# Hybrid decoder step on one core: the hand-over to the up-projection and the order of GpSimd's steps are rearranged

## The chip, the core and the metric

One core of a Trainium2 chip runs one launch of the whole step. The metric is the device time of the launch in microseconds (us), lower is better. TensorE does the matmuls, VectorE (DVE), ScalarE (ACT) and GpSimd (POOL) the rest, SyncE (SP) issues most of the transfers. Transfers issued by SyncE run on a hardware queue (q1 in the profile), those issued by GpSimd on a software queue (q0).

## What is computed

One layer of a decoder with two groups side by side: stick-breaking attention and an RG-LRU, then a convolutional feed-forward network. There are 512 prompt rows and 8 x 8 sample rows, 576 columns in the transposed layout that the kernel uses, and everything is float32. The part around the change:

```python
mix = jnp.concatenate([attn.astype(x.dtype), lru], axis=-1) @ w_out      # 2048 x 2048
x = x + gt1 * mix
hn2 = _rmsnorm(x, g_norm2) * (1.0 + sc2) + sh2
u = hn2 @ w_up                                                           # 2048 x 12288
uc, ffn_conv_new = _causal_dwconv(u, ffn_conv_prev, w_ffn_conv, b_ffn_conv)
ug, uv = jnp.split(uc, 2, axis=-1)
x = x + gt2 * ((jax.nn.gelu(ug) * uv) @ w_down)
```

## The kernel before

Each engine runs a program of its own, and semaphores order them. A float32 weight block of 128 x 1024 (raw) is split into two reduced-precision halves: ScalarE copies it to w_hi, VectorE subtracts and writes w_lo. TensorE multiplies w_hi by the high and low part of the activations and w_lo by the high part.

*The output projection* (out, lines L1037, L1467, L2015) makes 16 blocks of x. VectorE adds gate and residual (gated) and counts x2_ready. ScalarE squares each block, TensorE sums the squares (sum2) into two banks, and ScalarE turns them into the scale rs2. Beside the products TensorE works out the modulation rows that are still missing (ada_chunk); turn_mod transposes six of them with twelve small matmuls, and take_mod on VectorE adds the bias. s2 is 1 + sc2 times the norm's weight and comes from the modulation rows.

*The hand-over.* The 512-row norm and shift are applied in eight steps k: scaled (VectorE), shifted (ScalarE), parts_lo, parts_sums, sums_lo (VectorE, L2063 to L2081). The up-projection uses a scheme of seven products in place of eight for each pair of weight tiles, so besides the four plain quarters it needs sums of them, of the activations (parts_sums) as of the weights (up_sum). x3_ready counts the finished steps, and tile 0 of the up-projection starts with four products that follow it step by step. In the same stretch TensorE transposes the saved states of the convolution (L1071) and the new LRU states (L1074); ScalarE and VectorE copy the results to cv and crl, and GpSimd stores crl with six transfers and waits for them (L2412 to L2418).

*The up-projection* runs over 48 tiles j. Operand i of tile j is one of seven weight blocks; weight() names its buffer. The high and low parts sit in four slots in turn. SyncE loads five blocks a tile (load_tile, L590) and stores the gated result g of the tile before (store_g, L615). Operand 3 is a difference held in bx, made by an accumulating transfer on top of a plain one: add_term (L2391, issue L2396) waits for the plain load and for the accumulating load before, and adds the second block. VectorE's up_sum for operand 2 reads bx too, so it waits for that landing:

```python
                    loaded(dve, j, jj, 3 if i == 2 else 4)
                    out, term = w, bx[jj % 2] if i == 2 else raw[2]
                dve.tensor_tensor(out[:], term[:], w[:], ALU.add).then_inc(sem("sums_made"), 1)
```

In a step j VectorE (up_tile, L2155) goes through: last_gate of tile j-1, low 3, taps of the gate, low 4, taps of the value (both of tile j-1), sum 6, low 5, the product of gate and value, two partial sums, low 6, then for tile j+1 sum 1, low 0, sum 2, low 1, the value's first half of tile j (L2198), low 2. GpSimd (states, L2432) does, in this order: add_term(j+1), save of the convolution's last columns of tile j-1 (waits for the taps), put_states of tile j (both copy small pieces).

## Time and profile before

| | |
|---|---|
| median of three runs | 3053.43 us (3049.04 to 3053.83) |
| profiled execution, its own time | 3053.83 us |
| its span, first to last instruction | 3052.3 us |
| granted clock of TensorE, mean | 0.982 |
| TensorE busy | 2918.9 us, 96% of the span |
| VectorE busy | 1681.8 us, 55% |
| ScalarE busy | 1198.0 us, 39% |
| GpSimd busy | 366.7 us, 12% |
| up-projection, first to last matmul | 1313.5 to 2411.8 us |

Busy time is the time in which an engine executes; the rest is waiting or issue. A timeline row has start and duration in us, engine, line, operation, tiles written and read, and in brackets how long the engine was idle before it and what released it. A windows row has the stretch, its length, the busy us of TensorE, its weight loads, VectorE, ScalarE and GpSimd, each with its count of instructions, then the granted clock of TensorE as a share of full speed, the busy share of the DMA engines and GB/s. A queue row has packets, MB and share of the engines' time. A DMA row has size and us from issue to landing.

### The profile page before, as it was taken

To read this page: it belongs to the slowest core of one execution; us is meant where nothing else is said; L and a number is where in the kernel's file an instruction comes from. 1 tells how busy PE (TensorE), PEld (TensorE's weight loads), DVE (VectorE), ACT (ScalarE), POOL (GpSimd) and SP (SyncE) were. 2 spreads that over 40 slices of the span, in tenths; PEclk is the share of its full clock that TensorE was granted. 3 is DMA by queue.
4 is the path that set the end of the run, shared out by engine and by line. 5 is a ranking of instruction groups with operands and counts; after the bars stand their busy time and mean duration, and the time that the engine had idled before them with its cause. 6 is when DMAs were issued, how large, how long until landed. Compare 5 with 4: busy or idle time off the path is not lost.

```text
span 3052.3 us, 61178 instructions
## 1 busy us (share of the span) xinstructions
PE 2918.9 (96%) x24166; PEld 2749.0 (90%) x24166; DVE 1681.8 (55%) x2650; ACT 1198.0 (39%) x1457; POOL 366.7 (12%) x593
## 2 busy tenths in 40 slices
PE   6799999989999899959999999999999999999999
PEld 2499999868887799959999999999999999999999
DVE  0433333344454422288787887878788655555553
ACT  1444444444445311164444444444444422222222
POOL 0000000011221100002222222222222100000000
PEclk9799999999999999979999999999999999999999
DMA  9965555456767677626666666666666643333323
GB/s 338 329 177 157 153 158 148 139 159 191 230 199 220 191 208 204 170 64 164 159 145 164 145 160 156 157 157 145 163 144 161 198 118 103 105 105 106 106 83 105
DMA packets 708677, 494.87 MB, mean 162 GB/s; under 512 B 16089, under 2 KB 655951, under 8 KB 707293
## 3 DMA queue, kind: packets, MB, share of 16 engines
q1 hardware_dynamic: 634550, 378.56, 42.6%
q0 software_dynamic: 73824, 109.32, 15.3%
q10 hardware_dynamic: 144, 4.72, 0.4%
q8 instruction: 118, 1.93, 0.3%
q14 instruction: 41, 0.34, 0.0%
HBM read 458.47 MB, written 34.06 MB: 161 GB/s over the span
## 4 chain that ended last, share of the span: by engine, by line
PE 86%; DVE 5%; ACT 3%; DMA 3%; issue 1%; SPq 0%; POOL 0%; ACTq 0%; DVEq 0%; POOLq 0%
PE ps L704 40%; PE ps L1082 34%; PE ps L717 2%; DMA wide<-in_w_ada_dram 2%; PE ps L891 1%; PE ps L906 1%; PE ps L778 1%; PE ps L796 1%; PE ps L725 1%; PE ps L939 1%; ACT w_hi L1183 1%; PE ps L750 1%; PE ps L827 1%; PE ps L895 1%; PE ps L806 1%
## 5 line engine op out<-in xcount | busy, mean ns | idle before, releaser
L1082 PE MATMUL ps<-ops,w_hi 128*128 128x288 f32 x4608 | 921.8, 296 | 4.6 <-DVE w_lo L2002 4.6
L1082 PEld LDWEIGHTS ps<-ops,w_hi 128*128 128x128 f32 x4608 | 742.6, 189 | 5.1 <-DVE w_lo L2002 5.1
L1636 DVE TENSOR_TENSOR w_lo<-raw,w_hi 128x1024 fp32r<-128x1024 f32 x240 | 294.0, 1225 | 702.2 <-ACT w_hi L1183 701.1
L1082 PE MATMUL ps<-ops,w_lo 128*128 128x288 f32 x2304 | 679.7, 295 | 0.0
L1183 ACT ACTIVATE w_hi<-raw 128x1024 fp32r<-128x1024 f32 x240 | 253.7, 1057 | 747.8 <-PE ps L704 719.6
L704 PE MATMUL ps<-gs,w_hi 128*128 128x288 f32 x3072 | 536.4, 297 | 6.2 <-DVE gs L2152 3.9
L704 PEld LDWEIGHTS ps<-gs,w_hi 128*128 128x128 f32 x3072 | 454.6, 190 | 6.7 <-issue 4.1
L1082 PEld LDWEIGHTS ps<-ops,w_lo 128*128 128x128 f32 x2304 | 437.8, 190 | 0.0
L704 PE MATMUL ps<-act_hi,w_hi 128*128 128x288 f32 x1792 | 408.6, 310 | 22.1 <-DVE act_lo L1697 13.5
L704 PE MATMUL ps<-act_hi,w_lo 128*128 128x288 f32 x1792 | 387.1, 298 | 0.0
L704 PE MATMUL ps<-act_lo,w_hi 128*128 128x288 f32 x1792 | 386.1, 297 | 0.0
L704 PEld LDWEIGHTS ps<-act_hi,w_hi 128*128 128x128 f32 x1792 | 289.3, 191 | 49.3 <-issue 29.6
L704 PE MATMUL ps<-gs,w_lo 128*128 128x288 f32 x1536 | 329.9, 297 | 0.0
L704 PEld LDWEIGHTS ps<-act_lo,w_hi 128*128 128x128 f32 x1792 | 291.4, 191 | 0.0
L704 PEld LDWEIGHTS ps<-act_hi,w_lo 128*128 128x128 f32 x1792 | 291.4, 191 | 0.0
L1465 ACT ACTIVATE w_hi<-ax 128x1024 fp32r<-128x1024 f32 x144 | 152.9, 1062 | 266.3 <-PE ps L1082 252.3
L704 PEld LDWEIGHTS ps<-gs,w_lo 128*128 128x128 f32 x1536 | 248.6, 189 | 0.0
L2002 DVE TENSOR_TENSOR w_lo<-raw,w_hi 128x1024 fp32r<-128x1024 f32 x168 | 205.5, 1223 | 62.7 <-ACT w_hi L1465 62.7
L1465 ACT ACTIVATE w_hi<-raw 128x1024 fp32r<-128x1024 f32 x168 | 177.3, 1056 | 115.3 <-PE ps L1082 115.1
L2002 DVE TENSOR_TENSOR w_lo<-ax,w_hi 128x1024 fp32r<-128x1024 f32 x144 | 175.6, 1220 | 32.2 <-ACT w_hi L1465 32.2
L1082 PE MATMUL ps<-op,w_hi 128*128 128x288 f32 x768 | 157.5, 299 | 29.0 <-DVE ops L2080 29.0
L2123 DVE SCALAR_TENSOR_TENSOR uc<-up,vec,uc 128x592 f32<-128x592 f32 x192 | 159.7, 832 | 14.1 <-DVE uc L2123 9.2
(338 smaller groups left out, 3188.4 us busy)
## 6 DMA issues: line engine op xcount, KB each, us to landing
raw<-in_w_up_dram SPq DMA_DIRECT2D x168, 512.0 KB, 4.4
raw<-in_w_down_dram SPq DMA_DIRECT2D x128, 384.0 KB, 3.3
raw<-in_w_in_dram SPq DMA_DIRECT2D x80, 512.0 KB, 4.7
ada_q<-in_w_ada_dram SPq DMA_DIRECT2D x80, 512.0 KB, 5.6
wide<-in_w_ada_dram SPq DMA_DIRECT2D x32, 1024.0 KB, 11.2
page<-in_cache_k_dram POOLq DMA_DIRECT2D x64, 512.0 KB, 4.6
page<-in_cache_v_dram POOLq DMA_DIRECT2D x64, 512.0 KB, 4.4
ada_o<-in_w_ada_dram SPq DMA_DIRECT2D x48, 512.0 KB, 5.5
```

Source lines behind the costliest of these rows:

```text
L704: mm = pe.matmul(out[:, h, :], w[s][:, kk, :], x[:, row, h * HALF:(h + 1) * HALF], start=first and kk == kks[0] and w is w_hi and x is hi, ...
L717: mm = pe.matmul(ps[32 * j:32 * j + CW, bank, R0:R0 + P], cs[:, h * KB + kk, :], ring[:, slot, kk, :], start=False, stop=h == 1 and kk >= ...
L725: mm = pe.matmul(ps[:, bank, 448 + CB * j:448 + CB * (j + 1)], rows[:, j, :], sel[:], start=True, stop=True)
L750: mm = pe.matmul(ps[:, 1 + h, 0:HALF], neg_ones[:], sq[:, k % 2, h * HALF:(h + 1) * HALF], start=first, stop=last)
L778: mm = pe.matmul(ps[32 * j:32 * j + CW, bank, :], cs[:, WK * q + j, :], wide[:, (b + 4) % WIDE, j, :], start=q == 0, stop=q == 3, skip_gro ...
L796: pe.matmul(ps[:, b, c:c + QW[j]], kf[:, j * P:(j + 1) * P], qf[:, j * P:SEQ], start=True, stop=True)
L1082: mm = pe.matmul(ps[:, bank, 0:HALF], w[slot][:, kk, :], moving(i, kk, low), start=i not in ADDED and kk == 0 and w is w_hi and not low, s ...
L1183: act.activation(w_hi[s][:], raw[s][:], ACT.Copy).then_inc(hi_done, 1)
L1465: act.activation(w_hi[n % SLOTS if isinstance(n, int) else (7 * jj + i) % SLOTS][:], weight(j, jj, i)[:], ACT.Copy) \
L1636: dve.tensor_tensor(w_lo[s][:], raw[s][:], w_hi[s][:].bitcast(F32), ALU.subtract).then_inc(lo_done, 1)
L2002: dve.tensor_tensor(w_lo[slot][:], weight(j, jj, i)[:], w_hi[slot][:].bitcast(F32), ALU.subtract).then_inc(lo_done, 1)
L2123: dve.scalar_tensor_tensor(uc[which][:], up[which][:, w:w + SEQ + NB * 10], col, uc[which][:], ALU.mult, ALU.add).then_inc(done, 1)
```

## The change

Three things. In the hand-over, the sum for operand 1 and the low parts 0 and 1 of the first tile, until now made while VectorE waits for the last output product, and s2, until now made in the third quarter of the output projection, are made after the last output block; take_mod for the last modulation rows is moved ahead of them, the copies to crl come before the eight steps and not after them, and low 2 and 3 go together ahead of the wait for rs2. ScalarE copies the high part of operand 1 after rs2. On TensorE the transposes go to other banks and wait for the modulation rows, and the wait for the copies to crl moves from tile 1 ahead of tile 0. In the steady stage, GpSimd's step issues the accumulating load of tile j+1 at its end instead of its beginning.

```diff
@@ -1066,12 +1066,12 @@
 
             pe.wait_ge(sem("ffn_state_loaded"), 16)
             pe.wait_ge(sem("x2_ready"), KT)
-            pe.wait_ge(sem("rs2_ready"), 1)
+            pe.wait_ge(sem("mod_taken"), 20)
             for t in range(12):
-                mm = pe.transpose(ps[:, (7, 6, 3)[t // 4], (t % 4) * P:(t % 4 + 1) * P], str_[:, t, :], ident[:])
+                mm = pe.transpose(ps[:, (7, 4, 3)[t // 4], (t % 4) * P:(t % 4 + 1) * P], str_[:, t, :], ident[:])
             mm.then_inc(sem("ffn_state_turned"), 1)
             for t, n in ((0, P), (1, P), (2, 32)):
-                mm = pe.transpose(ps[0:n, 5, t * P:(t + 1) * P], lnew[:, t * P:t * P + n], ident[:])
+                mm = pe.transpose(ps[0:n, 2, t * P:(t + 1) * P], lnew[:, t * P:t * P + n], ident[:])
             mm.then_inc(sem("lnew_turned"), 1)
 
 
@@ -1090,9 +1090,6 @@
                 if not (isinstance(j, int) and j < 2):
                     pe.wait_ge(sem("c11_made"), again("c11_made", j - 1))
                     pe.wait_ge(sem("c12_made"), again("c12_made", j - 1))
-                if isinstance(j, int) and j == 1:
-                    pe.wait_ge(sem("lnew_taken"), 2)
-                    pe.wait_ge(sem("mod_taken"), 20)
                 if begin:
                     for i in range(4):
                         pe.wait_ge(lo_done, operand(j, i) + 1)
@@ -1162,6 +1159,7 @@
             cvf = cv[:].rearrange("p r m -> p (r m)")
 
             pe.wait_ge(sem("cv_taken"), 3)
+            pe.wait_ge(sem("lnew_taken"), 2)
             tiles_by_4(pe, up_tiles)
             pe.wait_ge(sem("c11_made"), again("c11_made", NFF - 1))
             pe.wait_ge(sem("c12_made"), again("c12_made", NFF - 1))
@@ -1472,7 +1470,6 @@
                         hi(u, 2 * j + 5)
                     if (i, j) == (3, 3):
                         up_hi(0, 0, 0)
-                        up_hi(0, 0, 1)
                     act.wait_ge(sem("x2_ready"), 4 * i + (j + 1))
                     wait(act, sem("sq2_used"), 4 * i + (j - 1))
                     act.activation(sq2[:, j % 2, :], X[:, bass.ds(4 * i + j, 1), :].rearrange("p a n -> p (a n)"), ACT.Square) \
@@ -1483,12 +1480,12 @@
             act.activation(flat2(rs2[:]), ps[:, 5:7, 0:HALF], ACT.Ln, bias=eps[:], scale=-1.0 / D).then_inc(sem("rs2_ready"), 1)
             act.wait_ge(sem("rs2_ready"), 1)
             act.activation(rs2[:], rs2[:], ACT.Exp, scale=-0.5).then_inc(sem("rs2_ready"), 1)
-            for i in range(2, 4):
+            for i in range(1, 4):
                 up_hi(0, 0, i)
             act.wait_ge(sem("ffn_state_turned"), 1)
             for q in range(3):
                 act.activation(cv[:].rearrange("p r m -> p (r m)")[:, 2 * NM + 512 * q:2 * NM + 512 * (q + 1)],
-                               ps[:, (7, 6, 3)[q], :], ACT.Copy).then_inc(sem("cv_taken"), 1)
+                               ps[:, (7, 4, 3)[q], :], ACT.Copy).then_inc(sem("cv_taken"), 1)
             act.wait_ge(sem("x2_saved"), 16 * KT)
             mtk = mt2[:, 0, :].rearrange("p (k n) -> p k n", n=SAMP)
 
@@ -1996,22 +1993,6 @@
                                          ALU.mult, ALU.add)
                 return dve.tensor_tensor, (tile_[:, SEQ:T].rearrange("p (b t) -> p b t", t=NS), t, base_s, ALU.add)
 
-            def up_lo(j, jj, i):
-                dve.wait_ge(hi_done, operand(j, i) + 1)
-                slot = (7 * jj + i) % SLOTS
-                dve.tensor_tensor(w_lo[slot][:], weight(j, jj, i)[:], w_hi[slot][:].bitcast(F32), ALU.subtract).then_inc(lo_done, 1)
-
-            def up_sum(j, jj, i):
-
-                w = ax[jj % 2]
-                if i == 1:
-                    loaded(dve, j, jj, 0)
-                    dve.wait_ge(s_raw[1], 16 * (B_FFN // SLOTS) + 16 * j + 16)
-                    out, term = raw[1], raw[1]
-                else:
-                    loaded(dve, j, jj, 3 if i == 2 else 4)
-                    out, term = w, bx[jj % 2] if i == 2 else raw[2]
-                dve.tensor_tensor(out[:], term[:], w[:], ALU.add).then_inc(sem("sums_made"), 1)
             def out(i):
                 u = turn(B_OUT, i, 8)
                 for j in range(4):
@@ -2022,15 +2003,6 @@
                         lo(u, k + 5)
                     if j == 0 and i:
                         take_mod(6, M_OUT - 6 + 6 * i, 4, 15 + i)
-                    if (i, j) == (2, 1):
-                        dve.wait_ge(sem("mod_taken"), 17)
-                        dve.scalar_tensor_tensor(s2[:], mod[:, 64:64 + KT, :], 1.0,
-                                                 vec[:, V_G2:V_G2 + KT].unsqueeze(2).to_broadcast([P, KT, CB]),
-                                                 ALU.add, ALU.mult).then_inc(sem("s2_ready"), 1)
-                    if (i, j) == (3, 3):
-                        up_sum(0, 0, 1)
-                        up_lo(0, 0, 0)
-                        up_lo(0, 0, 1)
                     dve.wait_ge(blk_used, u[0] + (k + 2))
                     dve.wait_ge(sem("ada_used"), 2 * (5 * NH + 6 * i + n + c))
                     b0 = 2 * (j % 2)
@@ -2048,10 +2020,38 @@
                     dve.wait_ge(sem("gated_part"), 4 * i + (j + 1))
                     f(*a).then_inc(sem("x2_ready"), 1)
             turns(dve, 4, out, 4)
+            take_mod(6, M_OUT + 18, 4, 19)
+
+            def up_lo(j, jj, i):
+                dve.wait_ge(hi_done, operand(j, i) + 1)
+                slot = (7 * jj + i) % SLOTS
+                dve.tensor_tensor(w_lo[slot][:], weight(j, jj, i)[:], w_hi[slot][:].bitcast(F32), ALU.subtract).then_inc(lo_done, 1)
+
+            def up_sum(j, jj, i):
+
+                w = ax[jj % 2]
+                if i == 1:
+                    loaded(dve, j, jj, 0)
+                    dve.wait_ge(s_raw[1], 16 * (B_FFN // SLOTS) + 16 * j + 16)
+                    out, term = raw[1], raw[1]
+                else:
+                    loaded(dve, j, jj, 3 if i == 2 else 4)
+                    out, term = w, bx[jj % 2] if i == 2 else raw[2]
+                dve.tensor_tensor(out[:], term[:], w[:], ALU.add).then_inc(sem("sums_made"), 1)
+            up_sum(0, 0, 1)
+            up_lo(0, 0, 0)
+            up_sum(0, 0, 2)
+            up_lo(0, 0, 1)
+            dve.wait_ge(sem("lnew_turned"), 1)
+            dve.tensor_copy(crl[:, 0:256], ps[:, 2, 0:256]).then_inc(sem("lnew_taken"), 1)
+            dve.tensor_copy(crl[0:32, 256:384], ps[0:32, 2, 256:384]).then_inc(sem("lnew_taken"), 1)
 
             dve.wait_ge(sem("x2_ready"), KT)
-            dve.wait_ge(sem("s2_ready"), 1)
+            dve.wait_ge(sem("mod_taken"), 20)
+            dve.wait_ge(blk_used, B_FFN)
             ch.open()
+            ch.link(dve.scalar_tensor_tensor(s2[:], mod[:, 64:64 + KT, :], 1.0,
+                                             vec[:, V_G2:V_G2 + KT].unsqueeze(2).to_broadcast([P, KT, CB]), ALU.add, ALU.mult))
 
             def scaled(k):
                 if k >= 3:
@@ -2083,17 +2083,15 @@
             s4 = mt2[:, 0, :].rearrange("p (k b t) -> p k b t", b=NB, t=NS)
             ch.link(dve.tensor_tensor(s4, X[:, :, SEQ:T].rearrange("p k (b t) -> p k b t", t=NS),
                                       s2[:, :, 0:NB].unsqueeze(3).to_broadcast(k4), ALU.mult))
-            up_sum(0, 0, 2)
+            up_lo(0, 0, 2)
+            up_lo(0, 0, 3)
             dve.wait_ge(sem("rs2_ready"), 2)
             scaled(0)
             s3 = mt2[:, 0, :].rearrange("p (k n) -> p k n", n=SAMP)
             ch.link(dve.tensor_tensor(s3, s3, rs2[:, SEQ:T].unsqueeze(1).to_broadcast([P, KT, SAMP]), ALU.mult))
             dve.tensor_tensor(s4, s4, mod[:, 48:48 + KT, 0:NB].unsqueeze(3).to_broadcast(k4), ALU.add).then_inc(sem("hs2_ready"), 1)
             dve.wait_ge(sem("hs2_ready"), 1)
-            up_lo(0, 0, 2)
             scaled(1)
-            take_mod(6, M_OUT + 18, 4, 19)
-            up_lo(0, 0, 3)
             dve.wait_ge(sem("x2_saved"), 16 * KT)
             for k in range(KB):
                 parts_lo(k)
@@ -2104,9 +2102,6 @@
                     scaled(k + 2)
             sums_lo(KB - 1)
             ch.close()
-            dve.wait_ge(sem("lnew_turned"), 1)
-            dve.tensor_copy(crl[:, 0:256], ps[:, 5, 0:256]).then_inc(sem("lnew_taken"), 1)
-            dve.tensor_copy(crl[0:32, 256:384], ps[0:32, 5, 256:384]).then_inc(sem("lnew_taken"), 1)
 
             dve.wait_ge(sem("x3_ready"), KB)
             for w in range(2):
@@ -2432,12 +2427,12 @@
             def states(q):
                 for jj in range(4):
                     j = 4 * q + jj
-                    if not (isinstance(j, int) and j == NFF - 1):
-                        add_term(j + 1, (jj + 1) % 4)
                     if not (isinstance(j, int) and j == 0):
                         save(0, j - 1, sem("gate_conv"))
                         save(1, j - 1, sem("value_conv"))
                     put_states(j)
+                    if not (isinstance(j, int) and j == NFF - 1):
+                        add_term(j + 1, (jj + 1) % 4)
             pool.wait_ge(sem("cv_taken"), 3)
             pool.wait_ge(sem("x3_ready"), KB)
             tiles_by_4(pool, states)
```

## Rows read from the trace of the kernel before

**Rows 1.** The page: busy time of TensorE, and the chain by engine.
```profile
PE 2918.9 (96%) x24166; PEld 2749.0 (90%) x24166; DVE 1681.8 (55%) x2650; ACT 1198.0 (39%) x1457; POOL 366.7 (12%) x593
...
PE 86%; DVE 5%; ACT 3%; DMA 3%; issue 1%; SPq 0%; POOL 0%; ACTq 0%; DVEq 0%; POOLq 0%
```

**Rows 2.** Waits, 1315 to 2440 us: us in total, times, longest.
```profile
PE ps L1082 <- DVE w_lo L2002: 4.6, 2, 3.1
```

**Rows 3.** Timeline of VectorE, s2 and the hand-over: start us, us.
```profile
1200.88 0.32 DVE L2027 SCALAR_TENSOR_TENSOR s<-mod,vec 128x160 f32<-128x160 f32 x1
...
1299.33 1.41 DVE L2060 SCALAR_TENSOR_TENSOR ht<-X,s,rs 128x512 f32<-128x512 f32 x2 [2.30 <-ACT rs L1485]
...
1306.90 0.45 DVE L2066 TENSOR_TENSOR op<-ht,op 128x288 fp32r<-128x288 f32 x1
...
1347.41 1.36 DVE L2080 TENSOR_TENSOR ops<-ht,ops 128x1152 fp32r<-128x1152 f32 x1 [1.23 <-ACT ops L1511]
```

**Rows 4.** Timeline of TensorE: hand-over, and the longest stand.
```profile
1296.36 1.40 PE L725 MATMUL ps<-sel,mod_rows_o 128*128 128x10 f32 x12
...
1368.24 0.85 PE L1082 MATMUL ps<-ops,w_hi 128*128 128x288 f32 x2 [3.08 <-DVE w_lo L2002]
```

**Rows 5.** Timeline of VectorE in tile 1, its late step.
```profile
1365.83 1.23 DVE L2014 TENSOR_TENSOR ax<-bx,ax 128x1024 f32<-128x1024 f32 x1 [6.70 <-DMA bx<-in_w_up_dram]
1366.97 1.22 DVE L2002 TENSOR_TENSOR w_lo<-raw,w_hi 128x1024 fp32r<-128x1024 f32 x1
```

**Rows 6.** Timeline of VectorE in a regular tile.
```profile
1827.28 1.22 DVE L2014 TENSOR_TENSOR ax<-raw,ax 128x1024 f32<-128x1024 f32 x1
...
1830.73 0.46 DVE L2198 TENSOR_TENSOR up<-ps,vsum 128x288 f32<-128x288 f32 x1 [0.47 <-PE ps L1082]
...
1849.52 1.22 DVE L2014 TENSOR_TENSOR ax<-bx,ax 128x1024 f32<-128x1024 f32 x1
```

**Rows 7.** Timeline of GpSimd, tile 1 and the same regular tile.
```profile
1357.76 1.67 POOL L2396 DMA_DIRECT2D bx<-in_w_up_dram  x1 [4.98 <-DMA out_dram<-crl]
...
1366.32 1.56 POOL L2396 DMA_DIRECT2D raw<-in_w_up_dram  x1 [6.54 <-DMA bx<-in_w_up_dram]
...
1378.32 0.82 POOL L2423 COPY up<-cv 128x16 f32<-128x16 f32 x2
...
1830.81 1.56 POOL L2396 DMA_DIRECT2D bx<-in_w_up_dram  x1 [8.51 <-DMA bx<-in_w_up_dram]
...
1843.83 0.82 POOL L2423 COPY up<-cv 128x16 f32 x2
```

**Rows 8.** Timeline of SyncE's queue at both places.
```profile
1368.22 0.37 SPq L598 DMA_DIRECT2D raw<-in_w_up_dram  x1
...
1844.08 1.00 SPq L598 DMA_DIRECT2D raw<-in_w_up_dram  x2
1845.33 0.97 SPq L618 DMA_DIRECT2D g_save<-gp  x1
1846.65 0.37 SPq L598 DMA_DIRECT2D raw<-in_w_up_dram  x1
```

**Rows 9.** The accumulating loads, line L2396, 1400 to 2380 us.
```profile
DMA to landing us min/median/max: 7.7/8.5/9.9
```

**Rows 10.** Two windows; DMA queues at 1368.5 to 1371.5 and 1831.5 to 1835.
```profile
1368.50:1371.50 3.00, 3.00 (x13) 3.00 (x14) 2.66 (x5) 2.91 (x5) 0.00 (x0) 0.50 1.15 138
...
1845.00:1851.50 6.50, 6.50 (x51) 6.50 (x51) 5.73 (x8) 2.42 (x3) 0.00 (x0) 1.00 0.96 286
...
q0 software_dynamic: 811, 0.42, 115.4%
...
q1 hardware_dynamic: 1825, 0.92, 92.5%
q0 software_dynamic: 6, 0.00, 0.7%
...
bx<-in_w_up_dram POOLq DMA_DIRECT2D x1, 512.0 KB, 8.5
```

## The prediction

> **What bounds the kernel now.** The page comes first: TensorE is busy nearly all of the span and the chain that ended last runs through its products [rows 1]. So an edit on another engine counts only where TensorE waits for that engine. The waits of the up-projection stage come next: in some 1,100 us it waited 4.6 us for a low part of a weight, in two stands, 3.1 the longest [rows 2]. Everything else there is hidden behind the products. Then the timelines: the hand-over from output projection to up-projection, and one late and one regular up tile, on VectorE, TensorE, GpSimd and SyncE [rows 3 to 8]. Last the DMA rows, for the one transfer that the change moves by most of a tile [rows 9, 10].
>
> In the hand-over VectorE is the bound. From 1299.3 us (rs2 arrives) it works to 1348.8, where the last of the eight operand blocks is done, with a gap of 1.23 us only before the last [rows 3], and TensorE waits for each block. In the regular stage the same step returns every 22.24 us (1827.28, 1849.52) [rows 6]: seven products of 3.18 us, so TensorE sets the pace and VectorE has slack.
>
> **Edit 1, the hand-over.** Four pieces leave the gap in which VectorE waited for the last output product, or the time before rs2, and now stand behind it: the sum for operand 1, low parts 0 and 1, and the forming of s2. Besides, the last modulation rows (take_mod) are now waited for first. They exist once TensorE's twelve small products end, 1296.36 + 1.40 = 1297.8 [rows 4]. From there it runs nine operations of 128x1024 (sum 1, low 0, sum 2, low 1, s4, low 2, low 3, two on mt2) at their spacing of 1.14 us (1365.83 to 1366.97) [rows 5], 10.3; scaled(0) and scaled(1), 1.41 each; s2, 0.32 [rows 3]; take_mod and two copies of the LRU states, small pieces of 64 to 256 columns that I put at 0.7 together by the s2 row; and some 0.3 for waits on its own results. Sum 14.4, so the first parts_lo starts near 1312.3, where it now starts at 1306.90 [rows 3]: 5.4 us later. ScalarE's first block then comes about as late, so I carry 5.5. The eight blocks last 41.9 us as before (1306.90 to 1348.77), so the stage's operands are complete near 1354.3.
>
> Against that stands a gain behind it. Now GpSimd stores the LRU states after the blocks, waits for these stores, and only then issues the accumulating load of tile 1 at 1357.76; VectorE needs it and gets it at 1365.83, and TensorE stood 3.08 us until 1368.24 [rows 4, 5, 7]. After that stand the granted clock was 0.50 (that is 1.2 GHz, not 2.4), and 13 matmuls took 3.0 us [rows 10], where 13 of a regular tile's 168 take 1.7: 1.3 us. With the stores done earlier the load is issued when its plain partner has landed, about 1359.2, and lands near 1367; low part 1 follows 2.4 us after the sum starts, 1369.3. TensorE, 5.5 us later than now, comes there at 1365.15 + 5.5 = 1370.65: no stand. Net: 5.5 - 3.1 - 1.3 = 1.1 us slower. If the weight loads issued beside it go first, two of them in 4 us (below), it lands near 1371 and costs up to 3 more. The bank changes (7, 4, 3 and 2 for 7, 6, 3 and 5) and the later waits on lnew_taken cost nothing: the 15 transposes lie in TensorE's wait for the blocks; without it they would be 1.8 us.
>
> **Edit 2, the order on GpSimd, 47 times.** Now a step issues the accumulating load of tile j+1, saves the states of tile j-1, puts those of j. After, the load comes last. In the regular stage the load is issued at 1830.81, its landing is 8.5 us later, 1839.3, which is also the median of all (7.7 to 9.9) [rows 7, 9, 10], and VectorE's sum 2 wants it at 1849.52: 10 us of slack [rows 6]. After, it waits for the value taps on VectorE, for save and for put, which end at 1843.83 + 0.82 = 1844.65 [rows 7]. It is issued 13.8 us later, lands near 1853.2 with the same 8.5, and sum 2 is late by 3.6 us.
>
> Does that reach TensorE? Not at first. Its product 5 of a tile ends at 1830.70 (VectorE was waiting for it and starts at 1830.73); products 6 and, of the next tile, 0 follow, so the one that needs low part 1 starts at 1830.70 + 2 x 3.18 = 1837.05. Run late, this low part is done 2.36 us after sum 2 starts (1365.83 to 1368.19) [rows 5, 6], so the sum may start at 1834.7, 7.4 us late. But the steps now close a ring: sum 2 of a tile, the taps of the tile before, save and put, the load of the next tile, its sum 2. Sum 2 to the end of put is 17.4 us at the regular pace (1827.28 to 1844.65), with VectorE waiting for TensorE in between [rows 6, 7]; late, as in tile 1, with all that it needs already there, it is 1365.83 to 1379.14, 13.3 us [rows 5, 7]. Ring time is thus 13.3 + the issue lag + the landing. Lag and landing together may be 22.24 - 13.3 = 8.9 us; each us above is lost in every tile once the slack is gone. The lag is 0 (registers worked out while a copy runs) to 0.5 (VectorE woke to a landing at 1365.83, GpSimd's next issue followed at 1366.32) [rows 5, 7].
>
> Now the landing. At 1844.65 the load meets a burst that it does not meet now: two weight loads from 1844.08, the store of g at 1845.33, another load at 1846.65 [rows 8], moving from 1845.0 to 1851.5 at 286 GB/s, 1.86 MB together [rows 10]. How the two queues share is to be read from today's meetings. With two hardware loads ahead (1831.5 to 1835.0) the software queue moved 6 packets against 1,825; its load, issued at 1830.81, landed at 1839.3, 4.3 us after them [rows 7]. In the other order (1368.5 to 1371.5) the software queue had all 811 packets, and a hardware load issued at 1368.22 came afterwards [rows 8, 10]. So they are served about in order of arrival. The two weight loads (1.05 MB; 0.92 MB took 3.5 us) keep the engines until 1849.0; the store of g, 128x576 floats or 0.29 MB, until 1850.1; its issue ends at 1846.3, the load's own, 1.56 us long, at 1846.2. If the load goes ahead of g it lands at 1849.0 + 4.3 = 1853.3, 8.7 us after 1844.65; behind g at 1854.4, 9.8 after, or 10.3 if the full lag of 0.5 comes on top. The trace does not show this meeting; I take 9.5, nearer to "behind g": the two issues end together, and some lag is likely to put the load second on most engines. Ring 22.8, 0.6 us a tile. Tile 1's sum starts near 1367, tile 2's at 1389.8, and 1370.65 + 22.24 - 2.36 = 1390.5 is allowed there: 0.7 us of slack are left and 45 tiles follow, 45 x 0.6 - 0.7 = 26.3 us.
>
> **A rule beside the rows.** In both meetings one queue moved next to nothing while the other moved [rows 10]. The Trainium skill, "DMA: Bandwidth & Descriptors", section "Queues, rings and completion order", states that each DMA engine alternates between the queues that it has work for, packet by packet. The sum by the rows is 26 us; by even sharing it is that of the sharing rival below, 58 us.
>
> **Sum.** The profiled execution took 3053.83 us (span 3052.3), 0.4 above the median 3053.43 of three. 3053.8 + 1.1 + 26.3 = 3081. Bounds of the ring: below 8.9 nothing, at 10.3 1.4 us a tile, 62 us.
>
> **Rivals.**
> - *No change*: the load goes ahead of g and lands within 8.9 us. For it: 8.5 is the usual landing and the bound is only 0.4 above. Against it: the burst is longer than the one it meets now. Then 3053.8 + 1.1 = 3055. This is the case on the other side; what decides is whether lag and landing stay below 8.9 us.
> - *Shared engines*: the load's data can start 2.2 us after issue (1366.32 to 1368.5), 1847.1; it takes 4.3 us alone (1835.0 to 1839.3); if half of the engines' time is its own for the 3.5 us in which it moves, it lands at 1847.1 + 4.3 + 3.5 = 1854.9, 10.3 after 1844.65. Ring 23.6, 1.3 us a tile, 45 x 1.3 - 0.7 = 58 us: 3113. Against it: no such sharing in rows 10.
> - *The hardware queue drains first*: then the load waits for the last load of the burst too, 1851.5 + 4.3 = 1855.8, 11.2 after. Ring 24.5, 2.2 us a tile, 98 us: 3153. Against it: a hardware load stood behind the software one at 1368.5.
> - *Only the gain at the start*: the 5.4 us of edit 1 are partly hidden by the waits that TensorE has in the blocks anyway, and only the 3.1 + 1.3 us remain: 3049. Against it: VectorE, not TensorE, paces the blocks, with its only long gap before the last [rows 3].
>
> **How the numbers follow.** A difference under 0.2% (6 us) can't be told from none. Forecast 0.41 (3065 to 3108), no change 0.27, sharing 0.14, drained 0.11, gain at the start 0.04 (4 us, so "same"), others 0.03, taken as faster. Slower: 0.41 + 0.14 + 0.11, less 0.01 that falls under 6 us, 0.65; same 0.27 + 0.04 + 0.01 = 0.32; faster 0.03. The range, 3051 to 3125, reaches from no change over the sharing rival, and leaves out the drained case and tails. 3081 is the forecast's own.
>
> **What would show it.** Edit 1: first parts_lo near 1312, last block near 1354, no stand at tile 1, the load of tile 1 issued near 1359. Edit 2: the accumulating load issued right behind put in each tile; its landing median near 9.2; VectorE's sum 2 waiting for it (longest 4 us or more); tiles of 22.8 us; TensorE standing 0.6 us a tile for low part 1 at an unchanged clock. I am wrong if landings stay near 8.5 and tiles at 22.24, or if landings go beyond 10.3.

## The result and the profile after

The changed kernel takes 3139.61 us (median of four executions, 3138.90 to 3140.74), the kernel before 3052.56 beside it (3049.04 to 3053.83): ratio 1.0287, 95% interval 1.0270 to 1.0305, 87 us slower. The forecast of 3081 had the sign and the ring that makes the loss, but the size lies outside its range, whose upper end was 3125. The profiled execution took 3148.14 us, with a span of 3146.6; sums over rows below are made against it, that is against 94.3 us more than the profiled execution before.

The page of the kernel after, TensorE's busy time and the chain, beside [rows 1]:

```profile
PE 2946.0 (94%) x24166; PEld 2765.5 (88%) x24166; DVE 1661.2 (53%) x2650; ACT 1192.9 (38%) x1457; POOL 431.7 (14%) x593
...
PE 51%; DMA 18%; DVE 14%; issue 7%; ACT 5%; POOL 3%; DVEq 1%; POOLq 0%; ACTq 0%; SPq 0%
```

TensorE is still busy for 94% of the span, but the chain tells that it no longer decides alone: DMA went from 3% to 18% of it, VectorE from 5% to 14%. By line the accumulating load has 16% (8% under each of the two names, bx and raw, that the profile gives to its pair of buffers), the low parts (w_lo) 4%, the taps (uc, L2118) 4%, GpSimd's save and put (cv, up) 1% each. These are the links of the ring that the prediction describes.

The waits of the kernel after, 1315 to 2540 us (us in total, times, longest), beside the one row of [rows 2]:

```profile
DVE ax L2040 <- DMA bx<-in_w_up_dram: 138.1, 24, 6.8
DVE ax L2040 <- DMA raw<-in_w_up_dram: 134.8, 23, 8.0
...
PE ps L1082 <- DVE w_lo L2028: 64.2, 41, 2.7
```

VectorE's sum 2 waits for the accumulating load in all 47 tiles, 5.8 us each, and TensorE stands 41 times for a low part, 64.2 us in total where it was 4.6.

**The hand-over after.** VectorE's timeline (start, us), beside [rows 3]:

```profile
1298.72 0.22 DVE L1638 TENSOR_TENSOR mod<-ps,vec 128x60 f32<-128x60 f32 x1 [3.28 <-PE ps L725]
...
1303.93 0.30 DVE L2053 SCALAR_TENSOR_TENSOR s<-mod,vec 128x160 f32<-128x160 f32 x1
...
1313.19 0.46 DVE L2066 TENSOR_TENSOR op<-ht,op 128x288 fp32r<-128x288 f32 x1
...
1353.72 1.36 DVE L2080 TENSOR_TENSOR ops<-ht,ops 128x1152 fp32r<-128x1152 f32 x1 [1.23 <-ACT ops L1508]
...
1369.19 1.23 DVE L2040 TENSOR_TENSOR ax<-bx,ax 128x1024 f32<-128x1024 f32 x1 [3.77 <-DMA bx<-in_w_up_dram]
```

This execution came to the hand-over 0.9 us later than the one before (its last output block at 1295.22 us and not 1294.30). Taken off, the first parts_lo starts at 1312.3, which is the forecast number, and the last block is done at 1354.2 (1354.3 was forecast). take_mod and the forming of s2, in the order that the edit gives them, are the rows at 1298.72 and 1303.93.

TensorE came later than these numbers say. The first row is its first product of tile 2 in the kernel before, the second the same product after, then TensorE's pace behind its stand at 1358.51 (shown below):

```profile
1388.91 0.43 PE L1082 MATMUL ps<-op,w_hi 128*128 128x288 f32 x2
...
1392.63 0.43 PE L1082 MATMUL ps<-op,w_hi 128*128 128x288 f32 x2
...
1358.50:1363.50 5.00, 4.99 (x21) 4.99 (x22) 4.96 (x8) 2.00 (x2) 1.67 (x1) 0.50 0.98 242
```

Counted from the last output block, TensorE is 2.8 us later at tile 2 than before (97.41 beside 94.61), where the forecast for this edit was 1.1. There is no stand at tile 1, as forecast. But behind the short stand ahead of 1358.51, which the kernel before has too (1.49 us, at 1352.19, and there the granted clock stayed 1.00), the clock was 0.50 for 5 us.

**The ring after.** GpSimd's timeline in tile 1 and in two regular tiles, beside [rows 7]:

```profile
1359.74 1.67 POOL L2391 DMA_DIRECT2D bx<-in_w_up_dram  x1 [4.13 <-DMA bx<-in_w_up_dram]
...
1382.45 1.56 POOL L2391 DMA_DIRECT2D raw<-in_w_up_dram  x1
...
1918.84 0.82 POOL L2418 COPY up<-cv 128x16 f32 x2
1919.60 1.54 POOL L2391 DMA_DIRECT2D raw<-in_w_up_dram  x1
...
1943.93 1.54 POOL L2391 DMA_DIRECT2D bx<-in_w_up_dram  x1
```

VectorE's in the same tiles, beside [rows 5, 6]:

```profile
1905.82 1.23 DVE L2040 TENSOR_TENSOR ax<-bx,ax 128x1024 f32<-128x1024 f32 x1 [5.74 <-DMA bx<-in_w_up_dram]
...
1910.74 1.23 DVE L2028 TENSOR_TENSOR w_lo<-bx,w_hi 128x1024 fp32r<-128x1024 f32 x1 [0.62 <-ACT w_hi L1463]
...
1912.87 0.84 DVE L2118 SCALAR_TENSOR_TENSOR uc<-up,vec,uc 128x592 f32<-128x592 f32 x1 [0.16 <-DVE uc L2118]
...
1930.17 1.23 DVE L2040 TENSOR_TENSOR ax<-raw,ax 128x1024 f32<-128x1024 f32 x1 [5.88 <-DMA raw<-in_w_up_dram]
```

The step is 24.33 us from issue to issue here; over the steady stage it is 24.28 (this kind of issue 22 times from 1454.5 to 2474.1, every second tile: 1019.6 / 42), where it was 22.24. Sum 2 to the next issue takes 13.78 (1905.82 to 1919.60), the issue to the next sum 2 10.57. In tile 1 the first part took 13.26 (1369.19 to 1382.45), as forecast. In the regular tile it is 0.5 longer: VectorE waits 0.62 us for a high part of ScalarE, where it was 0.33 in tile 1, and loses 0.1 at each of the two pairs of taps (0.16 between the first two). The issue comes with the end of the second put copy: the lag is nothing.

The accumulating loads of the kernel after, 1420 to 2480 us (count and first and last start; us from issue to landing), beside [rows 9]:

```profile
L2391 POOL DMA_DIRECT2D bx<-in_w_up_dram x22: 1535/1547/1557, 1454.5 to 2474.1; - x22
...
DMA to landing us min/median/max: 9.8/10.4/12.7
```

SyncE's queue around the issue of 1919.60, beside [rows 8]:

```profile
1919.08 1.00 SPq L598 DMA_DIRECT2D raw<-in_w_up_dram  x2
1920.33 0.94 SPq L618 DMA_DIRECT2D g_save<-gp  x1
1922.04 0.38 SPq L598 DMA_DIRECT2D bx<-in_w_up_dram  x1
```

And what each queue moved (packets, MB, share of the engines' time) in three stretches, 1920.0 to 1923.5, 1923.5 to 1926.5 and 1926.5 to 1929.5 us, beside the queue rows of [rows 10]:

```profile
q1 hardware_dynamic: 1771, 0.90, 90.3%
q0 software_dynamic: 1, 0.00, 0.1%
...
q0 software_dynamic: 611, 0.31, 82.4%
q1 hardware_dynamic: 465, 0.43, 48.1%
...
q1 hardware_dynamic: 901, 0.48, 63.7%
q0 software_dynamic: 423, 0.21, 54.7%
```

This is the meeting that the trace before did not show. While the two weight loads move, the software queue moves one packet: the accumulating load starts 3.9 us after its issue, as "in order of arrival" has it. Some 2.2 us of this it needs with nothing in its way too (in e8 below it is issued at 1926.15 and moves its first packets behind 1928.3), so the company costs it 1.7. And once started it does not have the engines to itself. The store of g and the load of bx, both issued after it, run beside it, and its 512 KB take until 1929.5, 6.0 us from the first packet, where 4.3 us from the end of the weight loads to the landing had been forecast. Half a microsecond from this stretch, 1927.0 to 1927.5:

```profile
q0 software_dynamic: 99, 0.05, 79.2%
q1 hardware_dynamic: 96, 0.06, 52.3%
```

The rule that each engine alternates between its queues packet by packet (the Trainium skill, "DMA: Bandwidth & Descriptors", "Queues, rings and completion order") agrees with the trace here, 99 packets beside 96. It does not agree with 1922.0 to 1923.5, where by e8's 2.2 us the software load could have started, and it moved 1 packet beside 979.

TensorE's clock and busy time of the kernel after, in the steady stage, behind the stand before 1908.24 and behind the one before 1932.58 (columns as in [rows 10]):

```profile
1430.00:2380.00 950.00, 895.32 (x6574) 886.52 (x6573) 684.50 (x902) 392.54 (x469) 243.81 (x276) 0.98 0.60 142
...
1909.50:1912.50 3.00, 3.00 (x25) 3.00 (x24) 2.38 (x5) 3.00 (x5) 0.00 (x0) 1.00 1.01 288
...
1934.50:1936.00 1.50, 1.50 (x8) 1.50 (x7) 0.93 (x1) 1.50 (x3) 0.00 (x0) 0.50 1.08 322
```

The stands themselves, TensorE's timeline of the same kernel, beside [rows 4]:

```profile
1358.51 0.85 PE L1082 MATMUL ps<-ops,w_hi 128*128 128x288 f32 x2 [1.38 <-DVE w_lo L2028]
...
1908.24 0.53 PE L1082 MATMUL ps<-ops,w_hi 128*128 128x288 f32 x2 [1.70 <-DVE w_lo L2028]
...
1932.58 0.53 PE L1082 MATMUL ps<-ops,w_hi 128*128 128x288 f32 x2 [1.80 <-DVE w_lo L2028]
```

Behind the stand before 1908.24 the granted clock stayed 1.00 (2.4 GHz); behind the one before 1932.58 it fell to 0.50 (1.2 GHz) for some 3.5 us. In the stage TensorE stood for 54.7 of 950 us. The 39.1 tiles that fit in it (950 / 24.28) are 870.2 us of work at full clock (39.1 x 22.24) and took 895.3: by this estimate 25 us went into the low clock. By the timeline they are not an addition to the loss: between sum 2 and the next issue VectorE has no wait for TensorE, and this part takes 13.78 us in the tile at full clock (1905.82 to 1919.60) and 13.76 in the one with the low clock (1930.17 to 1943.93). So the ring sets the pace whether TensorE stands or works slowly in the time that is over. No run tested that by itself.

### The profile page after: what moved, and what is told of

Same layout as the page of the kernel before. It is cut to its first block, busy times and chain, and to the rows that moved or that the text cites. A ratio compares the mean times of both kernels' runs of the same rounds, so it can differ in the third digit from the quotient of the medians.

```text
span 3146.6 us, 61176 instructions
## 1 busy us (share of the span) xinstructions
PE 2946.0 (94%) x24166; PEld 2765.5 (88%) x24166; DVE 1661.2 (53%) x2650; ACT 1192.9 (38%) x1457; POOL 431.7 (14%) x593
## 4 chain that ended last, share of the span: by engine, by line
PE 51%; DMA 18%; DVE 14%; issue 7%; ACT 5%; POOL 3%; DVEq 1%; POOLq 0%; ACTq 0%; SPq 0%
PE ps L704 39%; DMA bx<-in_w_up_dram 8%; DMA raw<-in_w_up_dram 8%; DVE w_lo L2028 4%; DVE uc L2118 4%; PE ps L717 2%; DMA wide<-in_w_ada_dram 1%; ACT w_hi L1463 1%; POOL up L2418 1%; POOL cv L2425 1%; PE ps L891 1%; PE ps L778 1%; PE ps L906 1%; PE ps L725 1%; PE ps L796 1%
## 5 line engine op out<-in xcount | busy, mean ns | idle before, releaser
L1082 PE MATMUL ps<-ops,w_hi 128*128 128x288 f32 x4608 | 940.5, 300 | 64.3 <-DVE w_lo L2028 64.2
L1082 PEld LDWEIGHTS ps<-ops,w_hi 128*128 128x128 f32 x4608 | 753.7, 192 | 74.8 <-DVE w_lo L2028 74.7
L1082 PE MATMUL ps<-ops,w_lo 128*128 128x288 f32 x2304 | 687.2, 298 | 0.0
L1082 PEld LDWEIGHTS ps<-ops,w_lo 128*128 128x128 f32 x2304 | 444.6, 193 | 0.0
L2424 POOL COPY cv<-up 128x2 f32 (+1 forms) x96 | 98.2, 1023 | 868.7 <-DVE uc L2118 868.7
```

The costliest lines, as they stand in the source:

```text
L1082: mm = pe.matmul(ps[:, bank, 0:HALF], w[slot][:, kk, :], moving(i, kk, low), start=i not in ADDED and kk == 0 and w is w_hi and not low, s ...
L2424: pool.tensor_copy(cv[:, 0:2, m], up[which][:, SEQ:SEQ + 2].unsqueeze(2)).then_inc(sem("cv_saved"), 1)
```

## The experiments

All ratios are to the kernel before, run on the same chip in the same stretch (3050.67, 3050.19 and 3051.26 us in the three groups, 3052.56 for the kernel after). First all of them in one table, in order of the landing; the ring is the mean distance of the loads' issues, and "TensorE for w_lo" is that wait's total from 1315 to 2540 us.

| kernel | in the way of the accumulating load | landing, median | ring | TensorE for w_lo | median us | ratio (95%) |
|---|---|---|---|---|---|---|
| e8 | nothing; the weight loads wait for it | 6.5 | 22.24 | 1.8 | 3050.07 | 1.0008 (0.9995 to 1.0021) |
| e9, both edits | as e8 | 6.5 | 22.24 | 1.5 | 3051.90 | 1.0007 (0.9991 to 1.0023) |
| e4 | nothing; issued between the saves | 6.6 | 22.22 | 1.1 | 3051.96 | 1.0015 (0.9997 to 1.0033) |
| e6 | two weight loads ahead | 8.2 | 22.24 | 3.6 | 3051.38 | 1.0006 (0.9996 to 1.0016) |
| before | two hardware loads ahead, at another time of the tile | 8.5 [rows 9] | 22.24 | 4.6 | | 1 |
| e5 | weight loads ahead, store of g behind | 9.0 | 22.79 | 14.4 | 3077.21 | 1.0096 (1.0074 to 1.0117) |
| e1 | weight loads ahead, g and bx behind | 10.2 | 24.09 | 66.7 | 3134.57 | 1.0269 (1.0234 to 1.0303) |
| after | the same, with edit 1 | 10.4 | 24.28 | 64.2 | 3139.61 | 1.0287 (1.0270 to 1.0305) |
| e3 | the same, issued 0.8 us earlier | 11.1 | 24.27 | 66.1 | 3139.97 | 1.0298 (1.0268 to 1.0328) |

Of e2 and e7 (other edits) the text tells below.

**e1, the order alone.** The kernel before with edit 2 and nothing of edit 1:

```diff
-                    if not (isinstance(j, int) and j == NFF - 1):
-                        add_term(j + 1, (jj + 1) % 4)
                     if not (isinstance(j, int) and j == 0):
                         save(0, j - 1, sem("gate_conv"))
                         save(1, j - 1, sem("value_conv"))
                     put_states(j)
+                    if not (isinstance(j, int) and j == NFF - 1):
+                        add_term(j + 1, (jj + 1) % 4)
```

> The kernel before with edit 2 alone: GpSimd issues the accumulating load at the end of its step. Theory A (the ring: sum 2, taps, save and put, load, next sum 2) says that this edit holds the whole loss: a tile takes 24.3 us in place of 22.24 and the time is 3137 to 3141 us. Theory B (the late hand-over of edit 1 puts the stage behind and it never catches up) says 3053 to 3060. Theory C (both needed) says something between, 3070 to 3120.

The loads of e1, 1420 to 2400 us, and TensorE's wait, from 1315 us:

```profile
DMA to landing us min/median/max: 9.6/10.2/11.9
```

```profile
PE ps L1082 <- DVE w_lo L2002: 66.7, 43, 3.0
```

3134.57 us, a little under the 3137 expected, 1.0269: the order alone makes 84 of the 87 us.

**e2, the hand-over alone.** The kernel after with the two lines of the diff above moved back:

> The changed kernel with GpSimd's old order, so edit 1 alone. Theory A: 3053 to 3055 us, 1 to 2 us more than before; the eight blocks end about 5.5 us later, tile 1 has no long stand of TensorE for a low part. Theory B: near 3140. Theory C: between.

Measured 3055.57 us, ratio 1.0023 (1.0006 to 1.0039). TensorE's waits of e2 from 1315 us:

```profile
PE ps L1082 <- DVE ops L2080: 33.5, 8, 18.9
...
PE ps L1082 <- DVE w_lo L2028: 1.4, 2, 0.8
```

In the kernel before, over a stretch from 1200 us, the first of these is 29.0 and the second 4.6: 4.5 us more ahead of the blocks, 3.2 less behind them, the trade that was forecast, and from the last output block to the last product of the up-projection the stage is 2.0 us longer (1291.47 to 2411.0 beside 1294.30 to 2411.8). The forecast for this edit was 1.1. e9 below has the same hand-over at 1.0007 (0.9991 to 1.0023). The two intervals, 2 to 12 us and -3 to 7 us, have 2 to 7 in common, and by the times the price can't be told closer. By the traces it is 2.0 us here, 2.8 in the kernel after, and 0.5 in e9 (last output block at 1297.12, first product of tile 2 at 1392.28). In e9 the granted clock stayed 1.00 behind TensorE's last short stand of the hand-over, in the kernel after it was 0.50 for 5 us.

**e3, the load ahead of put.** As e1, but add_term is called after the two saves and before put_states:

```diff
                         save(1, j - 1, sem("value_conv"))
+                    if not (isinstance(j, int) and j == NFF - 1):
+                        add_term(j + 1, (jj + 1) % 4)
                     put_states(j)
```

> As the order edit alone, but the load is issued after the two saves and before put, 0.8 us earlier in the ring. If the landing counts from the issue (10.4 us, a fixed price), each tile is 0.8 us shorter: 36 us less than the order edit alone, near 3102. If the start of its data is set by the two weight loads in front, which SyncE issues at the same moment as before, the landing grows by as much and 10 us or less are saved: 3128 to 3138.

GpSimd's timeline of e3 in a regular tile, and the landing of its loads:

```profile
1913.24 1.54 POOL L2396 DMA_DIRECT2D raw<-in_w_up_dram  x1
1914.13 2.04 POOL L2423 COPY up<-cv 128x16 f32 x2
```

```profile
DMA to landing us min/median/max: 10.6/11.1/12.3
```

3139.97 us, so nothing is won: the engines' part is 0.8 us shorter and the landing 0.9 longer than in e1. Over this distance it is not the issue on GpSimd that dates the landing, but the two weight loads, which are issued when they were. The put copies show a side price: run beside the load's issue they take 2.04 us and not 0.82.

**e4, the load between the saves.** As e1, but add_term between the save of the gate and that of the value:

```diff
+                    if not (isinstance(j, int) and j == 0):
+                        save(0, j - 1, sem("gate_conv"))
                     if not (isinstance(j, int) and j == NFF - 1):
                         add_term(j + 1, (jj + 1) % 4)
                     if not (isinstance(j, int) and j == 0):
-                        save(0, j - 1, sem("gate_conv"))
                         save(1, j - 1, sem("value_conv"))
```

> The load is issued after the save of the gate and before that of the value, so nearly a third of a tile before the end of put. Theory A: its landing (8 to 9 us) ends before sum 2 wants it, the ring is below 22.24 us and nothing is lost: 3051 to 3056. A theory in which it is the place behind the taps as such, GpSimd's copies beside a busy VectorE, that costs: near 3137.

The loads of e4, 1420 to 2400 us:

```profile
DMA to landing us min/median/max: 6.3/6.6/7.5
```

No loss, and a landing of 6.6 us where 8 to 9 were expected. The load still waits for taps of VectorE, so a ring is there as well; but it leaves before SyncE's burst (issued at 1902.80, the burst from 1907.50) and has next to nothing beside it. (That it comes earlier too, ahead of the value taps, mixes two causes. The next three keep its place and change only what SyncE issues.)

**e5, e6, e8: who is in the way.** All three have the order of e1. In e5 SyncE issues the load of bx behind that of ax:

```diff
-                if twin:
-                    held(lo_done, twin[0])
-                one(bx[jj % 2], sem(f"w21_loaded{jj % 2}"), 0, value)
...
                 one(ax[jj % 2], sem(f"w11_loaded{jj % 2}"), 0, gate)
+                if twin:
+                    held(lo_done, twin[0])
+                one(bx[jj % 2], sem(f"w21_loaded{jj % 2}"), 0, value)
```

> The order edit alone (3134.57 us before this run, ring 24.1 to 24.3 us, landing 10.2) with one more change: SyncE issues the next tile's load of bx only behind its load of ax, so that it no longer runs beside the accumulating load; the two weight loads ahead of it and the store of g stay. Theory 'followers stretch the load' (first in is served first, but once the accumulating load runs it shares the engines with what was issued after it): one of two followers gone, so the landing falls by 0.8 to 1.6 us, the ring to 22.7 to 23.4, time 3074 to 3105. Rival 'only the two weight loads ahead set it': landing and time as with the order edit, 3135 within 6.

In e6 the store of g stands behind it as well, so that nothing is issued behind the accumulating load while it runs:

```diff
-            def load_tile(j, jj):
+            def load_tile(j, jj, stored=None):
...
                 one(bx[jj % 2], sem(f"w21_loaded{jj % 2}"), 0, value)
+                if stored is not None and not (isinstance(stored, int) and stored < 0):
+                    store_g(stored)
...
-                        load_tile(j + 1, (jj + 1) % 4)
-                    if not (isinstance(j, int) and j == 0):
-                        store_g(j - 1)
+                        load_tile(j + 1, (jj + 1) % 4, j - 2)
+                    else:
+                        store_g(j - 2)
```

> As the run before it, and the store of g is issued behind the next tile's loads of raw, ax and bx as well, so that nothing is issued behind the accumulating load while it runs; only the two weight loads stand ahead of it. Theory 'followers stretch the load': landing 8.3 to 8.5 us (3.9 behind the weight loads and about 4.4 to 4.6 of its own), ring at most 22.2, time 3051 to 3080. Rival 'only the two weight loads ahead set it': 3135 within 6. Second rival, the load is slow by itself behind any traffic (some 6.6 us from its first packet): landing 10 to 10.5, 3120 to 3140.

In e8 only the two weight loads are held, and with them all that SyncE issues behind them:

```diff
                 held(lo_done, free[1])
+                if not begin:
+                    held(sem("term_added"), 16 * j + 16)
                 one(raw[2], s_raw[2], 1, gate)
```

> The order edit alone, and SyncE holds the two weight loads of a tile (raw, halves 3 and 4), with the store of g and the load of bx behind them, until that tile's accumulating load has landed, so that it has the engines to itself. Theory (landing in the ring decides, the engines' part of 13.5 to 13.8 us is unchanged): landing 6.3 to 7.0 as in the run with the load between the saves, ring 20.0 to 20.8, which is under the 21.1 us that TensorE needs for a tile, so 3051 to 3060 if the two weight loads, now some 2 us later against their use, still arrive in time, and up to 3090 if they don't. Rival (the load is slow because of where it stands among GpSimd's copies, not because of traffic): landing above 9 and 3120 or more.

The loads of e5, from 1420 us:

```profile
DMA to landing us min/median/max: 8.5/9.0/9.9
```

VectorE's sum 2 in a tile of e5:

```profile
1909.95 1.23 DVE L2014 TENSOR_TENSOR ax<-bx,ax 128x1024 f32<-128x1024 f32 x1 [4.44 <-DMA bx<-in_w_up_dram]
```

The loads of e6 and then those of e8, the same stretch:

```profile
DMA to landing us min/median/max: 7.8/8.2/9.3
```

```profile
DMA to landing us min/median/max: 6.3/6.5/6.8
```

The software queue of e8 with no other beside it, 1927.5 to 1931.0 us:

```profile
q0 software_dynamic: 789, 0.40, 92.6%
```

Each transfer taken out of the way shortens the landing: 10.2, 9.0, 8.2, 6.5. The load of bx behind it costs 1.2 us, the store of g behind it 0.8, the two weight loads ahead of it 1.7. So the theory of the followers holds, and "only the weight loads ahead count", which had e5 and e6 at 3135, is refuted by both. And the time follows the ring: e5's is 22.79, 0.55 above the bound of 22.24, and 45 x 0.55 = 25 us beside 27 measured. In e6 and e8 13.8 + 8.2 = 22.0 and 13.8 + 6.5 = 20.3 stay under it, VectorE still waits for the load in every tile, and TensorE pays nothing. (The expectation of e8 names 21.1 us as TensorE's tile; it is 22.24, and e8 ran at that.)

**e9, the whole change with e8's wait.**

> The whole change (both edits) with SyncE holding the two weight loads of a tile, and with them the store of g and the load of bx, until that tile's accumulating load has landed. Theory (the loss is the ring's landing, edit 1 costs 1 to 2 us, and the two add up): landing about 6.5 us, no wait of TensorE for w_lo in the steady tiles, ratio to the kernel before 1.0023 within 0.0015, some 3052 to 3058 us. Rival (both edits together cost something that neither does alone, as the ratios 1.0023 and 1.0269 beside 1.0287 would leave room for): ratio 1.005 or more.

1.0007 (0.9991 to 1.0023), just below the 1.0008 to 1.0038 expected, landing 6.5. With both edits in place and the burst held back the loss of 87 us is gone; the rival of a cost that only the pair has is out.

**e7, the gain of edit 1 without its price.** The kernel before, where ScalarE and not VectorE copies the LRU states into crl, ahead of the eight blocks:

```diff
@@ ScalarE, behind its copies into cv @@
+            act.wait_ge(sem("lnew_turned"), 1)
+            act.activation(crl[:, 0:256], ps[:, 5, 0:256], ACT.Copy).then_inc(sem("lnew_taken"), 1)
+            act.activation(crl[0:32, 256:384], ps[0:32, 5, 256:384], ACT.Copy).then_inc(sem("lnew_taken"), 1)
@@ VectorE, behind the blocks @@
-            dve.wait_ge(sem("lnew_turned"), 1)
-            dve.tensor_copy(crl[:, 0:256], ps[:, 5, 0:256]).then_inc(sem("lnew_taken"), 1)
-            dve.tensor_copy(crl[0:32, 256:384], ps[0:32, 5, 256:384]).then_inc(sem("lnew_taken"), 1)
```

> The kernel before with one change: the two copies into crl, which VectorE makes behind the last block of the hand-over, are made by ScalarE behind its copies into cv. GpSimd's state stores and with them its accumulating load of tile 1 start earlier, and VectorE's stay for that load (6.7 us idle ahead of sum 2 of tile 1, TensorE stands 3.1 at 1368) goes. Theory: 2.5 to 4.4 us less, 3046 to 3048 beside 3050.7, ratio 0.9986 within 0.0006. Rival: TensorE's stand only moves one tile on, ratio 1.000.

Measured 3046.11 us, ratio 0.9989 (0.9980 to 0.9999): by the ratio 3.4 us faster than the kernel before, with an interval of 0.3 to 6 us that only just leaves out none. GpSimd's row for the load of tile 1 in e7, VectorE's sum 2 there, and TensorE's waits from 1200 to 1420 us:

```profile
1352.92 1.67 POOL L2396 DMA_DIRECT2D bx<-in_w_up_dram  x1 [47.02 <-DMA bx<-in_w_up_dram]
```

```profile
1362.20 1.23 DVE L2017 TENSOR_TENSOR ax<-bx,ax 128x1024 f32<-128x1024 f32 x1 [3.70 <-DMA bx<-in_w_up_dram]
```

```profile
PE ps L1082 <- DVE ops L2083: 30.9, 8, 14.1
...
PE ps L1082 <- DVE w_lo L2005: 1.1, 1, 1.1
```

The load leaves 4.8 us earlier than in [rows 7], and the stand of 3.08 us of [rows 4] is not there; it does not come back a tile later. That is within the 2.5 to 4.4 us of the expectation.

## Why the prediction was wrong

*What bounds the kernel.* Right. Time was lost where TensorE waited or ran at the low clock behind a wait, and the two parts of the change came out as parts: 1.0023 and 1.0269 alone, 1.0287 together.

*Edit 1.* Right on VectorE and GpSimd up to the issue: first parts_lo at 1312.3, the last block at 1354.2 for 1354.3, the load of tile 1 issued at 1359.74 - 0.9 = 1358.8 for 1359.2. Two steps behind it missed and cancelled. The load landed late, sum 2 of tile 1 started at 1369.19 - 0.9 = 1368.3 for 1367. And TensorE, which was to come "5.5 us later than now", came to tile 1 some 2 us later than that (its first product at 1370.38 - 0.9, beside 1361.82 before), behind 5 us at the clock of 0.50 for which the sum had no term. As both were late, there was no stand at tile 1, and at tile 2 the slack was the 0.7 us of the forecast: sum 2 at 1392.76, product 0 from 1392.63 and 3.18 us long, low part 1 done 2.36 us after the sum started. The net price, 1.1 in the forecast, was 2.8 in this execution, 2.0 in e2 and 0.5 in e9.

*Edit 2, the ring.* Right: the load comes right behind put, sum 2 waits for it in every tile, and the time is 45 times what the ring is longer than 22.24 us. By the profile 45 x 2.04 - 0.7 + 2.8 = 94 us, beside 94.3. (The median is 8.5 us below the profiled execution. At the ring of e1, 24.09, the first term is 83 us, beside 84 measured there.)

*Its size.* This failed, in two terms of "Ring 22.8". The term "I take 9.5, nearer to 'behind g'" for lag and landing measured 10.5 (24.28 - 13.78), with no lag; and the 13.3 us of the engines measured 13.8. That is 1.0 and 0.5 us a tile, 67 us over 45 tiles, beside the 26.3 forecast for the ring. (22.8 is 0.56 above 22.24 and was carried as 0.6 a tile; unrounded the 26.3 are 24.5.)

*Why the landing was mis-sized.* The step was "So they are served about in order of arrival". It was read from two meetings in which the second transfer could be seen to start late, but in neither did the second run beside what was issued after it. The start of the load came out as this rule says. What failed is the other half, that the load once started has the engines to itself as in the 4.3 us before. In the second meeting of [rows 10] it had: hardware loads issued 1.9 and 2.3 us behind it moved nothing for the 3 us in which it moved 811 packets. Here the store of g, issued 0.7 us behind it, and the load of bx, 2.4 behind it, moved beside it. What can be seen to differ is that here the hardware queue was moving when these two were issued; no run tests whether that decides. Nor is "arrival" the start of the issue. In the first meeting SyncE's timeline of the kernel before has one of the two loads "ahead" issued 0.3 us behind the accumulating load (1830.81), and it moved first all the same:

```profile
1831.11 0.37 SPq L598 DMA_DIRECT2D ax<-in_w_up_dram  x1
```

The rival of shared engines had the sharing, 10.3 us after the put, nearest to what was found (10.5), but with another picture: start after 2.2 us and half speed from there. It began after 3.9, and shared with those issued behind it, not with the weight loads ahead. It was refused with "no such sharing in rows 10". That was so, but in both meetings one queue had been idle when the other began; the step was to take them for this one. With 10.5 and 13.3 the sum would have been 3053.8 + 1.1 + 45 x 1.56 - 0.7 = 3124; the rest is the engines' part.

*Why the engines' part was.* 13.3 was taken from tile 1, whose code stands outside the loop, and it is right there: after, tiles 1 to 3 take 13.3 and so do the last two. In the loop the same steps take 13.8. Why the loop is slower no run tests. It was given no range, so the upper end of the ring, 13.3 + 10.3, was below what came.

*The other rivals.* "The hardware queue drains first" had a ring of 24.5 and 3153, nearest of all to the measured time, yet by a mechanism that did not occur: the load moved 611 packets while g and bx moved too. "No change" fails by 1.6 us a tile. "Only the gain at the start" is not what happened, but e7 shows that this gain could be had alone.

*Unchanged clock.* Wrong: it fell to 0.50 behind some of the stands, as after the one in [rows 10].

## What to carry to other kernels

When an edit moves a transfer behind work that waits for its own landing, close the ring, and compare engines' part plus landing with the tile time: below it the edit is free (e6 and e8), above it every tile pays, so that half a microsecond of error in a term is 22 us here. The landing must be taken in the company that the transfer will have: what stands ahead sets its start, and what is issued behind it can stretch it, so list both before taking an old landing. Ordering the other queue around the transfer (one wait, e8) mended what moving it on its own engine by 0.8 us (e3) could not; moving it ahead of the whole burst (e4) did too.

## What the runs showed of the hardware

- A load on the software queue issued 0.5 us behind two hardware loads moved 1 packet while they moved 1,771, began 3.9 us after its issue (some 2.2 with nothing in its way), and then shared with hardware transfers issued up to 2.4 us after it (99 packets beside 96 in half a microsecond).
- In the kernel before, hardware loads issued 1.9 us behind such a load, with no other hardware transfer under way, did not share with it (811 packets beside none) [rows 8, 10].
- The accumulating load of 512 KB lands in 6.5 us with nothing beside it (0.40 MB in the stretch with 92.6% of the engines' time), 8.2 behind two weight loads, 10.2 with the store of g and the load of bx behind it as well.
- GpSimd's two small copies took 2.04 us beside the issue of its own load in a regular tile of e3, and 0.82 in the kernels before and after, where no issue runs beside them.
- Of two stands of TensorE of 1.70 and 1.80 us, the granted clock stayed 1.00 behind the one and fell to 0.50 behind the other. At the same place of the hand-over it stayed 1.00 behind 1.49 us (before) and was 0.50 for 5 us behind 1.38 us (after).
- The same steps of VectorE and GpSimd took 13.26 us in the tiles outside the loop and 13.78 in the loop.
